# The recurrence's output projection, its norm and its residual moved into the first feed-forward program

### Which function is being tuned?

```python
def rms_norm(x, g):
    xf = x.astype(jnp.float32)
    y = xf * lax.rsqrt(jnp.mean(xf * xf, axis=-1, keepdims=True) + RMS_EPS)
    return (y * g.astype(jnp.float32)).astype(x.dtype)

def conv_ffn(x, w_up, conv_w, conv_b, w_down):
    h = x @ w_up
    ...          # causal depthwise convolution over 3 tokens, + conv_b
    a, u = jnp.split(h, 2, axis=-1)
    return (jax.nn.gelu(a, approximate=True) * u) @ w_down

def reference(...):          # x: (8, 2048, 1024) float32
    for l in range(DEPTH):   # DEPTH = 2
        h = rms_norm(x, norm_g[l, 0])
        if l < N_A_LAYERS:   # layer 0
            h = rwkv7_time_mix(h, ...)      # ends in: (y * g) @ w_o_rwkv
        else:                # layer 1
            h = swa_sink_attention(h, k_sh, v_sh, ...)
        x = x + rms_norm(h, norm_g[l, 1])
        h = conv_ffn(rms_norm(x, norm_g[l, 2]), w_up[l], conv_w[l], conv_b[l], w_down[l])
        x = x + rms_norm(h, norm_g[l, 3])
        ...                  # after layer 0: shared keys and values
    return x
```

### What was edited?

`rwkv_out` and its class are removed. The recurrence issues the read of the output weights in its slot 27, and the reads of three groups of `zs` at step 31 of its stores. `ffn(k, 0)` begins with the four groups' projections; between them stand the post-norm statistics of the group before and the pre-norm of the group two before, in the form that `ffn` had already (sums as columns, a power on GpSimd, a spread by matmul). The last group's norm and residual stand among the first steps of the up-projection. The fourth group of `zs` and all of `x` are read at the start of `ffn(k, 0)`.

```diff
 OFF_Z = 98432
 OFF_W = 131200
+OFF_WO = 65536 + 16384
...
+    d_wo, d_zl = k.sem("d_wo"), [k.sem("d_zl%d" % i) for i in range(4)]
+    wo = k.bf(OFF_WO, 8 * 1024).rearrange("p (k f) -> p k f", k=8)
+    zl = [k.bf(OFF_WO + 16384 + i * 8192, 8 * 512).rearrange("p (c t) -> p c t", c=8) for i in range(3)]
...
+        def out_weights():
+            w.wait_ge(p_k, 24)
+            w.wait_ge(p_r, 24)
+            w.wait_ge(p_v, 24)
+            e.dma_start(out=wo, in_=d["w_o_rwkv"][:, :, :]).then_inc(d_wo, 16)
...
+            if u == 27: out_weights()
...
+            if m == 31:
+                w.wait_ge(p_k, NU)
+                w.wait_ge(p_r, NU)
+                w.wait_ge(p_v, NU)
+                w.wait_ge(d_z[0], stored(30))
+                w.wait_ge(d_z[1], stored(29))
+                for tg in range(3):
+                    e.dma_start(out=zl[tg], in_=d["zs"][tg, :, :, :]).then_inc(d_zl[tg], 16)
...
-def rwkv_out(k):   (whole function removed, with class PostNorm)
...
+    OFF_D = k.wtop
...
+    if l == 0:
+        wo = k.bf(OFF_WO, 8 * 1024).rearrange("p (k f) -> p k f", k=8)
+        zT = [k.bf(OFF_WO + 16384 + i * 8192, 8 * 512).rearrange("p (c t) -> p c t", c=8) for i in range(3)]
+        zT.append(k.bf(OFF_D, 8 * 512).rearrange("p (c t) -> p c t", c=8))
+        d_wo, d_x, d_zl = k.sem("d_wo"), [k.sem("d_x%d" % i) for i in range(4)], [k.sem("d_zl%d" % i) for i in range(4)]
+        p_fo, v_fo, a_fs = k.sem("p_fo"), k.sem("v_fo"), k.sem("a_fs")
...
-    norm = lambda stage, g: 8 * l + 2 * stage + g
+    FRONT = 4
+    LATER = [(1, 0), (1, 1), (2, 0), (2, 1), (3, 0), (3, 1)]
+    ORDER = [[(4, 0), (4, 1), (0, 0), (4, 2), (0, 1), (4, 3)] + LATER, [(0, 0), (0, 1)] + LATER][l]
+    norm = lambda stage, g: 12 * l + ORDER.index((stage, g))
+    added = lambda hf: 32 + 16 * (2 * l + hf)
...
+                if l == 0:
+                    w.wait_ge(v_fo, 32)
...
+        def project(G, oc):
+            j = 8 * G + oc
+            w.wait_ge(d_wo, 16)
+            w.wait_ge(d_zl[G], 16)
+            if j >= 6:
+                w.wait_ge(v_fo, j - 5)
+            for kk in range(8):
+                ins = e.matmul(k.bank(j % 6), wo[:, kk, oc * 128:(oc + 1) * 128], zT[G][:, kk, :], start=kk == 0, stop=kk == 7)
+            ins.then_inc(p_fo, 1)
+
+        if l == 0:
+            for f in range(4):
+                for oc in range(8):
+                    project(f, oc)
+                    if f > 0 and oc == 1: stat(FRONT, f - 1)
+                    if f > 0 and oc == 3: spread(FRONT, f - 1)
+                    if f > 1 and oc == 5: stat(0, f - 2)
+                    if f > 1 and oc == 7: spread(0, f - 2)
+        else:
+            stat(0, 0)
+            stat(0, 1)
+            spread(0, 0)
+            spread(0, 1)
         for hf in range(2):
...
+                if l == 0 and hf == 0 and n == 0: stat(FRONT, 3)
+                if l == 0 and hf == 0 and n == 2: spread(FRONT, 3)
...
+        def front_square(G, oc):
+            w.wait_ge(v_fo, 8 * G + oc + 1)
+            if G > 1:
+                w.wait_ge(p_ns, norm(FRONT, G - 2) + 1)
+            e.activation(sq[G % 2][:, oc, :], o[:, oc, gs[G % 2]], AF.Square).then_inc(a_fs, 1)
...
+        if l == 0:
+            for f in range(4):
+                for oc in range(8):
+                    front_square(f, oc)
+                    if f > 1 and oc == 3: squares(0, f - 2)
...
+        def front_out(G, oc):
+            w.wait_ge(p_fo, 8 * G + oc + 1)
+            if G > 1:
+                w.wait_ge(g_dx, 8 * (G - 2) + oc + 1)
+            e.tensor_copy(o[:, oc, gs[G % 2]], k.bank((8 * G + oc) % 6)).then_inc(v_fo, 1)
+
+        def front_scaled(G, c):
+            w.wait_ge(p_nb, norm(FRONT, G) + 1)
+            e.scalar_tensor_tensor(o[:, c, gs[G % 2]], o[:, c, gs[G % 2]], k.pcol(1, c), k.bank(7), ALU.mult, ALU.mult).then_inc(v_nm, 1)
+
+        if l == 0:
+            for f in range(4):
+                for oc in range(8):
+                    front_out(f, oc)
+                    if f > 0 and oc == 1: mean(FRONT, f - 1)
+                    if f > 0 and oc >= 4:
+                        front_scaled(f - 1, 2 * (oc - 4))
+                        front_scaled(f - 1, 2 * (oc - 4) + 1)
+                    if f > 1 and oc == 6: mean(0, f - 2)
+                    if f > 2 and oc < 2:
+                        for c in range(4 * oc, 4 * oc + 4): normed(0, 0, c)
+            for c in range(8): normed(0, 1, c)
+        else:
+            mean(0, 0)
+            mean(0, 1)
+            for c in range(8): normed(0, 0, c)
+            for c in range(8): normed(0, 1, c)
...
+                if l == 0 and hf == 0 and n == 0: mean(FRONT, 3)
+                if l == 0 and hf == 0 and 3 <= n < 11: front_scaled(3, n - 3)
...
+        def front_residual(G, c):
+            w.wait_ge(d_x[G], 32)
+            w.wait_ge(v_nm, NM0 + 8 * norm(FRONT, G) + c + 1)
+            e.tensor_tensor(xs(c, G // 2, G % 2), xs(c, G // 2, G % 2), o[:, c, gs[G % 2]], ALU.add).then_inc(g_dx, 1)
...
+        if l == 0:
+            for f in range(3):
+                root(FRONT, f)
+                for c in range(8):
+                    front_residual(f, c)
+                    if f > 0 and c == 5: root(0, f - 1)
...
+                if l == 0 and hf == 0 and n == 0: root(FRONT, 3)
+                if l == 0 and hf == 0 and 4 <= n < 12: front_residual(3, n - 4)
...
+    def sp_front(e, w):
+        e.dma_start(out=zT[3], in_=d["zs"][3, :, :, :]).then_inc(d_zl[3], 16)
+        for G in range(4):
+            e.dma_start(out=k.xT[:, :, G * 512:(G + 1) * 512], in_=d["x"][G, :, :, :]).then_inc(d_x[G], 16)
...
-        rwkv_out(k)
```

More of the change, by code:

```diff
@@ L210, in first_norm @@
     k.run(pe=pe, act=act, dve=dve, pool=pool, sp=sp)
[L213 to L268, removed]
@@ L1081, in sp @@
         w.wait_ge(d_z[1], stored(NU + 1))
-    k.run(pe=pe, act=act, dve=dve, pool=pool, sp=sp)
[L1084 to L1116, removed]
     k.run(pe=pe, act=act, dve=dve, pool=pool, sp=sp)
@@ L1192, in stat @@
                 w.wait_ge(a_ns, 8 * (4 * l + 2 * stage + g + 1))
+            elif stage == FRONT:
+                w.wait_ge(a_fs, 8 * (g + 1))
             else:
                 w.wait_ge(a_os, 16 * (2 * l + stage - 2) + 15 + g)
+            src = h[:, :, gs[g]] if stage == 0 else sq[g % 2]
             w.wait_ge(v_ne, Q)
@@ L1197, in stat @@
                 for c in range(8):
-                    ins = e.matmul(k.bank(6, tb, tb + 1), sq[g][:, c, tb * 128:(tb + 1) * 128], k.onesb[:, 0:1], start=c == 0, stop=c == 7)
+                    ins = e.matmul(k.bank(6, tb, tb + 1), src[:, c, tb * 128:(tb + 1) * 128], k.onesb[:, 0:1], start=c == 0, stop=c == 7)
             ins.then_inc(p_ns, 1)
@@ L1205, in spread @@
             for tb in range(4):
-                ins = e.matmul(k.bank(7, tb * 128, (tb + 1) * 128), rs[:, g, tb:tb + 1].to_broadcast([128, 128]), k.ident, start=True, stop=True)
+                ins = e.matmul(k.bank(7, tb * 128, (tb + 1) * 128), rs[:, Q % 2, tb:tb + 1].to_broadcast([128, 128]), k.ident, start=True, stop=True)
             ins.then_inc(p_nb, 1)
[L1209 to L1212, removed]
+        def project(G, oc):
[20 more added lines that the diff above has]
+            spread(0, 1)
         for hf in range(2):
@@ L1238, in squares @@
         def squares(stage, g):
-            Q = norm(stage, g)
-            w.wait_ge(p_ns, Q - 1)
             if stage == 1:
@@ L1243, in squares @@
                 w.wait_ge(v_cv, base(0) + 44)
+                w.wait_ge(g_dx, added(0))
             for c in range(8):
-                e.activation(sq[g][:, c, :], xs(c, stage, g), AF.Square).then_inc(a_ns, 1)
+                if l == 0 and stage == 0:
+                    w.wait_ge(g_dx, 8 * g + c + 1)
+                dst = h[:, c, gs[g]] if stage == 0 else sq[g][:, c, :]
+                e.activation(dst, xs(c, stage, g), AF.Square).then_inc(a_ns, 1)
+        def front_square(G, oc):
[3 more added lines that the diff above has]
+            e.activation(sq[G % 2][:, oc, :], o[:, oc, gs[G % 2]], AF.Square).then_inc(a_fs, 1)
         def out_square(hf, oc, g):
@@ L1260, in conv @@
             w.wait_ge(g_G, i - 1)
-            if n < 4:
-                stage = 2 * hf
-                w.wait_ge(p_ns, norm(stage, 0) + 1 if n < 2 else norm(stage, 1) + 1)
+            if n < 4 and hf == 1:
+                w.wait_ge(p_ns, norm(2, n // 2) + 1)
+            if n < 4 and hf == 0 and l == 0:
+                w.wait_ge(p_ns, norm(FRONT, 2 + n // 2) + 1)
             e.activation(cv[n % 4], pair(n), AF.Identity, bias=cb(ch), scale=cw(2, ch)).then_inc(a_cv, 1)
@@ L1268, in gate @@
             e.activation(cv[(n - 1) % 4], cv[(n - 1) % 4], AF.Gelu_apprx_tanh).then_inc(a_ge, 1)
-        squares(0, 0)
-        squares(0, 1)
+        if l == 0:
[4 more added lines that the diff above has]
+        else:
+            squares(0, 0)
+            squares(0, 1)
         for hf in range(2):
@@ L1312, in mean, with normed @@
```

(39 more changed lines are left out.)

### What does the profiler show before the change?

One profiled execution on the slowest core, in us unless ns is written; L12 is line 12 of the kernel. 1 busy time (PEld: TensorE's weight loads), 2 busy tenths in 40 slices (PEclk: granted clock), 3 DMA queues, 4 the chain that ended last, 5 costly groups with the idle time before them and its releaser, 6 DMA issues. The chain is left out here.

```text
span 2688.2 us, 67417 instructions; the slowest of 8 cores (2653.5 to 2688.2 us)
## 1 busy us (share of the span) xinstructions
PE 2164.0 (81%) x26752; PEld 1194.0 (44%) x26752; DVE 1494.5 (56%) x2187; ACT 1163.9 (43%) x1912; POOL 1079.3 (40%) x1053
## 2 busy tenths in 40 slices
PE   2278988888888846459999996688998669999995
PEld 0045655556555632134444443344554334444442
DVE  5356656666654514757727842366655447727842
ACT  3046555566565521134514420266656334514420
POOL 0236666667566531435415623200201234415623
PEclk7689988999998957779999997789897679999997
DMA  5222131221221116034443531611110034444733
GB/s 184 43 53 42 31 60 31 43 56 35 44 44 32 21 31 198 0 55 72 73 84 56 90 62 30 91 24 23 33 17 1 1 55 76 74 79 87 122 63 90
DMA packets 84532, 155.00 MB, mean 58 GB/s; under 512 B 33760, under 2 KB 35040, under 8 KB 82688
## 3 DMA queue, kind: packets, MB, share of 16 engines
q0 software_dynamic: 52480, 109.86, 25.0%
q1 hardware_dynamic: 31744, 40.84, 4.6%
HBM read 244.77 MB, written 15.73 MB: 97 GB/s over the span
## 5 line engine op out<-in xcount | busy, mean ns | idle before, releaser
L1172 PE MATMUL pp<-arena 128*128 128x512 bf16 x2816 | 612.5, 380 | 11.7 <-DVE arena L1320 11.3
L1172 PEld LDWEIGHTS pp<-arena 128*128 128x128 bf16 x2816 | 275.6, 98 | 345.0 <-issue 17.5
L1264 ACT ACTIVATE arena<-pp,par_sb 128x1024 f32<-128x1024 f32 x176 | 211.9, 1204 | 332.5 <-PE pp L1172 332.3
L1374 POOL TENSOR_TENSOR arena<-arena 128x1024 bf16<-128x1024 f32 x88 | 207.4, 2356 | 320.1 <-DVE arena L1292 201.0
L1185 PE MATMUL pp<-arena 128*128 128x512 bf16 x1408 | 309.2, 382 | 0.0
L1288 DVE SCALAR_TENSOR_TENSOR arena<-pp,par_sb,arena 128x1023 f32<-128x1023 f32 x176 | 225.5, 1281 | 106.0 <-ACT arena L1264 105.8
L752 ACT ACTIVATE arena<-pp 128x1536 bf16<-128x1536 f32 (+1 forms) x160 | 204.8, 1280 | 76.1 <-PE pp L576 62.9
L1290 DVE SCALAR_TENSOR_TENSOR arena<-pp,par_sb,arena 128x1022 f32<-128x1022 f32 x176 | 225.5, 1281 | 19.1 <-DVE arena L1288 0.9
L442 PE MATMUL pp<-arena 128*128 128x512 bf16 x768 | 203.2, 410 | 31.8 <-DVE arena L814 20.9
L1185 PEld LDWEIGHTS pp<-arena 128*128 128x128 bf16 x1408 | 138.6, 99 | 167.5 <-issue 4.9
L1326 DVE COPY arena<-pp 128x512 f32<-128x512 f32 x64 | 43.9, 690 | 225.7 <-PE pp L1185 225.7
(11 more groups left out here) (222 smaller groups left out, 4512.8 us busy)
## 6 DMA issues: line engine op xcount, KB each, us to landing
arena<-w_up POOLq DMA_DIRECT2D x176, 256.0 KB, 4.6
arena<-w_rkv POOLq DMA_DIRECT2D x32, 768.0 KB, 7.2
arena<-w_down POOLq DMA_DIRECT2D x32, 704.0 KB, 6.6
arena<-x SPq DMA_DIRECT2D x8, 2048.0 KB, 21.0
arena<-w_q POOLq DMA_DIRECT2D x32, 256.0 KB, 4.5
y<-arena SPq DMA_DIRECT2D x32, 256.0 KB, 2.4
arena<-zs SPq DMA_DIRECT2D x4, 1024.0 KB, 21.7
hs<-arena SPq DMA_DIRECT2D x3, 1026.0 KB, 4.7
```

The costliest lines, as they stand in the source:

```text
L1172: ins = e.matmul(k.bank((n % 3) * 2 + g), wup[N % NW][:, kk, :], h[:, kk, gs[g]], start=kk == 0, stop=kk == 7)
L1264: e.activation(cv[n % 4], pair(n), AF.Identity, bias=cb(ch), scale=cw(2, ch)).then_inc(a_cv, 1)
L1374: e.tensor_tensor(G[:, i, :], cv[(2 * i) % 4], cv[(2 * i + 1) % 4], ALU.mult).then_inc(g_G, 1)
```

### What were the times without the change?

| | us |
|---|---|
| median of 3 runs | 2687.25 |
| lowest and highest | 2685.32, 2688.21 |
| the profiled execution, its own time | 2690.13 |
| span of its slowest core (core 1) | 2688.2 |
| PE busy | 2164.0 (81%) |
| DVE busy | 1494.5 (56%) |
| ACT busy | 1163.9 (43%) |
| POOL busy | 1079.3 (40%) |
| mean granted TensorE clock, core 1 | 0.885 |

### What happened to the run time?

Faster: a run takes 3.0% less time than it did.

| | before | after |
|---|---|---|
| median of four runs, us | 2687.73 | 2606.82 |
| ratio, with its 95% interval | | 0.9695 (0.9676 to 0.9714) |
| the profiled execution, its own time | 2690.13 | 2604.64 |
| span of its slowest core | 2688.2 (core 1) | 2602.4 (core 2) |
| median span of the eight cores | 2669.0 | 2592.5 |

The kernel is 81 us faster; 2607 had been forecast.

What follows compares the result with a forecast made beforehand. The kernel was taken as bound by a chain, 178 us from recurrence to up-projection; groups and pre-norm of about 86 us, 5 for clock and some 6 for starts and stores gave about 97, so 2607 us, range 2588 to 2628.

Steps and rivals of the forecast that it cites:

- The total, 2607 us: Whole kernel: output stage about 97 us instead of 178, saving some 80 us; 2607 us, range 2588 to 2628.
- The wait for the weights: Before the first projection matmul: TensorE's 25.05 us load wait goes, as weights and three result groups are read in the recurrence's tail.
- Lets norm, residual and pre-norm of one group run under the projection of the next: Output stage: one group's work overlaps the next group's projection, leaving mostly 256 projection matmuls, 56 us or 14 a group.
- The groups: 16 and 17, 24, 24 and 5.4 us: Four projection groups, the second with its statistics, then the last half of the pre-norm: about 86 us together.
- six additions of 1.56 us: Third and fourth group: residual additions on GpSimd, starting some 12 us in, precede the next pre-norm's root; about 24 us each.
- the price of an addition: Residual on GpSimd: 1.56 us each, taken from a GpSimd operation of this shape, 12.49 / 8.
- 5 us for the lower clock: Output stage: 5 us added to the groups' sum for stretches at the lower clock.
- 6 us for program starts and for stores queued behind the 3 MB of reads: Output stage: some 6 us added for program starts and stores that queue behind the reads in the recurrence's tail.
- The last group's norm under the up-projection: After the first up-projection matmul: the last group's norm runs there at about 1 to 2 us.

### Why the prediction came out as it did

The main cause of the 81 us is that the recurrence's output stage, from the recurrence's last operation to the first up-projection matmul, fell from 176.5 to 92.7 us as medians of the eight cores. It has three parts. The start, mostly the wait for the output weights and results, fell from 21.6 to 3.9 us: 18 us. The norm's shorter form in the merged program gives 41 us: with the early reads and the merged program kept but the groups strictly one after another, the stretch from first projection matmul to first up-projection matmul was 113.8 us, against 154.9 before. The interleaving, with the last group's norm under the up-projection, gives the last 25 us, to 88.8. Given back are some 6 us in the recurrence and 2 us in the feed-forward.

- The total, 2607 us, was met (2606.82). It was counted from what is left on TensorE and its holds after the change, and this did not need to know what made the old stage long. That it was met to 0.2 us is luck: the new stage with all that is lost around it was put at some 99 us and took 92.7 + 6 + 2, about 101 us, so that the medians of the cores give a saving of 76 us; the other 5 us are the scatter of where the slowest core ends its recurrence (997 us before, 993 us after).
- The wait for the weights would vanish. Right: with the reads put back alone the kernel lost 24 us by the ratios and 21 us in the median span. Alone they would have been worth 9 us to the kernel before, since its evictions then waited 17.8 us for x.
- "Lets norm, residual and pre-norm of one group run under the projection of the next": right as a mechanism, but it was named as the whole of the saving beside the load wait, and it is 25 of 66 us. The prediction never priced the old group's 30.6 us. In them VectorE spent 12.35 us beside GpSimd's products, both reading the arena; in the new form, even serial, eight scalings that have their second factor in PSUM, the memory that matmuls write, take 5.36 us, and a group takes 21.3 us. Swapping the two engines' roles in the old program, without moving the factor to PSUM, left VectorE at 11.4 us and the group at 27.6 us, so who follows whom is worth 3 us of a group at most. In that kernel an operation of VectorE with both inputs in the arena took 0.75 us when begun before GpSimd started and 1.75 us beside it, so what slows VectorE is that both engines read the arena at once. This accounts for some 6 of the 9.3 us by which a group's period fell, by comparison of the two programs; no run moved the factor alone. The three periods make 28 of the 41 us, and 13 lie behind the last group's evictions (46 us to the up-projection before, 33 in the serial form); the rest, such as the cheaper sum and the merging of the programs, was not taken apart further.
- The groups: 16 and 17, 24, 24 and 5.4 us were forecast. Core 2 shows about 31 for the first two, 23.9, 26.7 and 5.7, in all 87.2 us against 86.4. The prediction had the third and fourth long because the pre-norm's root stands behind six additions of 1.56 us. The root is what releases TensorE there, and the first addition starts 12.1 us into the third group, where 12 had been said. But an addition takes 1.24 us, which takes 1.9 us off six of them; 1.05 us come back, since the fifth addition waits for a scaling that stands behind VectorE's seventh eviction (idle 1.05 us at 1046.69 us). And the root is the last hold by 1.1 us only: with the root two additions earlier TensorE's wait fell from 3.66 to 2.58 us, released then by VectorE's last scalings, which stand behind the eighth eviction and must be done before the spread may overwrite their bank. The step that failed is the price of an addition, and that the additions alone set the length.
- 5 us for the lower clock. The size was right on core 2: two spreads of 2.05 instead of 1.13 us, 16 matmuls in 5.34 instead of 3.62 us, and 78 in 18.93 us where 0.218 us each give 17.0, together 5.5 us. They are inside the measured 87.2 us, which is about 81.7 us without them. So the groups at full clock were put 5 us too long, that 86.4 agrees with 87.2 is luck, and with its 5 us for the clock the forecast for this stretch was 4 us too long.
- 6 us for program starts and for stores queued behind the 3 MB of reads. The start is 3.9 us. The stores held nothing up: the last four intervals between variance roots are 7.5, 9.4, 10.9 and 12.1 us in both kernels. The 6 us are lost some 100 us earlier, during the read of the output weights: three steps of the recurrence take 76.8 us instead of 70.6, and with the read one slot later the long step moved with it (27.3 us one step on, where a core of the changed kernel had 28 us one step earlier). The cost had the right size by luck, at another place.
- The last group's norm under the up-projection: 1 to 2 us forecast, 2.6 us measured, by the fifth convolution of the first half (21.74 us after the first up-projection matmul instead of 19.13) and no more after it. About 0.9 of it is the half clock of the first matmuls.

On the doubled VectorE time, the Trainium skill, SBUF — State Buffer, section "SBUF: two separate sides", says that VectorE with two inputs in SBUF, where the arena lies, and a GpSimd operation that reads SBUF take turns on one shared pair of ports, each holding it for a whole instruction. The traces agree that the two delay each other: with both inputs in the arena VectorE took 0.75 us before GpSimd started and 1.75 us beside it, GpSimd 1.27 us alone and 1.71 us beside VectorE, and with one input in PSUM VectorE took 0.74 us though GpSimd was at work. That each holds the ports for its whole instruction they do not show: a pair of operations took 1.67 us, less than 0.67 and 1.23 us, the steps from one operation to the next of each engine alone, together.

### What carries over to other kernels?

Before an overlap is credited, price the old stage's period engine by engine: here the serial version of the new form already gave 41 of 66 us. A factor that VectorE applies while GpSimd reads the arena is better left in PSUM, where the spread by matmul puts it: eight operations took 5.36 us so, and 12.35 us with both inputs in the arena. And a large read that is moved off one path is paid for where it lands: here 18 us of wait were bought with 6 us of recurrence.

### What did the hardware show that was not expected?

Beside the 2 MB read of the output weights TensorE sat idle on "issue", which stands for time in which an engine waited for nothing that the profile shows. Core 5 of the changed kernel, TensorE, with the read in flight from 842.5 to 862 us:

```profile
845.75 0.54 PE L474 MATMUL pp<-cstb_sb,arena 64*64 64x64 bf16 x23 [0.91 <-issue]
...
854.04 0.21 PE L515 MATMUL pp<-arena 64*64 64x64 bf16 x1 [1.66 <-issue]
...
860.53 0.19 PE L573 MATMUL pp<-arena 64*64 64x64 bf16 x1 [1.51 <-issue]
```

In the 70 us that end 80 us before the last variance root, which hold the whole read in the changed kernel and also with the read one slot later, such waits sum to 2.1 us as the median of the cores before, 6.3 us in the changed kernel, 1.9 us with the reads put back and 4.2 us with the read one slot later. So they are 4.2 of the 6.2 us that the recurrence lost, and 2.1 of the 4.4 us with the later read; what the rest is stays open.

The DMA records tell what these waits were for. The three matmuls above start 1.43, 1.43 and 1.37 us after the end of a 16 KB transfer of the kind "instruction" (queue q8). On the eight cores together the changed kernel has 32 waits on "issue" of over 0.6 us in that stretch, and all 32 end 1.2 to 1.6 us after such a transfer, where only 7% of the stretch lies so close behind one. So TensorE waited for its instructions. The transfers themselves took 1.0 us as the median in the changed kernel and in the one before, so they were not slower, but too late; whether they stood behind the read, and why they came late without it, is not shown. The Trainium skill, Runtime: NRT & Kernel Launch, section "Instruction fetch mechanics", says that the sequencers refill their instruction memory through DMA queues of their own, at a cost that is mostly hidden. The trace agrees on the queue; the cost was not hidden here, with single waits of up to 3.1 us.

A small wait came back multiplied in the granted clock. With TensorE's two waits for the pre-norm's spread shortened from 3.66 to 2.58 us, its mean clock in the front rose from 0.88 to 0.93 on core 3 and its busy time fell by 3.5 us as the median of the cores, so 2.2 us less of waiting made the front 5.6 us shorter. Of the projection matmuls 7 to 19 by core took over 0.5 us then, and 16 to 36 in the changed kernel, where at full clock one takes 0.38 us.
